# Latent attention's entry: sums placed inside projection units, key copies on one engine, accumulator banks dealt by position

### Which function is being tuned?

```python
def mla_mixer(h, w_dqkv, q_norm, w_uq, kv_norm, w_ukv, w_o, cos, sin):
    a = h @ w_dqkv                                     # 1024 -> 384 + 256 + 32
    c_q, c_kv, k_rope = jnp.split(a, [384, 640], axis=-1)
    c_q = rmsnorm(c_q, q_norm)
    c_kv = rmsnorm(c_kv, kv_norm)
    q = (c_q @ w_uq).reshape(B, L, 16, 96)             # 64 plain, 32 rotary
    q = jnp.concatenate([q[..., :64], apply_rope(q[..., 64:], cos, sin)], axis=-1)
    kv = (c_kv @ w_ukv).reshape(B, L, 16, 64 + 64)
    k_nope, v = jnp.split(kv, [64], axis=-1)
    k_rope = apply_rope(k_rope[:, :, None, :], cos, sin)   # one rotary key for all heads
    k = jnp.concatenate([k_nope, broadcast(k_rope)], axis=-1)
    # per block of 128 queries: softmax(q k^T * scale + causal mask) v, then @ w_o
```

### Which lines change?

- The column sum that gives the norm `rn` goes from the end of unit 1 to inside unit 2 (ahead of its sixth of eight tiles).
- The query squares' column sum goes into unit 5 (ahead of its third tile), into another pair of banks. DVE turns it into `ms` ahead of the last square addition, ACT's root of it comes ahead of a weight split, and DVE's three steps that refine it come ahead of the rotary key and write to `ct` straight away.
- The key and value sums come right after unit 5 without the wait for its result to be read; the five single-column sums go to bank 0 of pair 0. The first two jobs no longer wait for `kvms`.
- All eight copies of the rotary key into `k8` are made by ACT; before, DVE made four.
- Jobs are dealt to banks by a table; a job waits for the job that last had its bank. Before, the first eleven went round eight banks and all later ones took one and the same bank.
- Head 1's scores come ahead of the last of the four jobs between; DVE scales out those jobs between head 0's probabilities instead of ahead of them all.

```diff
--- before.py
+++ after.py
@@ -1871,13 +1871,23 @@
     JOBS = FIRST_JOBS + PRE_JOBS + [job for x in range(len(SEQ)) for job in JOB_AT[x]]
     job_summed.declare(*[(j.kind, j.at) for j in JOBS if not j.last])
     job_read.declare(*[(j.kind, j.at) for j in JOBS if not j.last])
-    JOB_BANKS = [PS[1][:, 1, :], PS[2][:, 0, :], PS[2][:, 1, :], PS[0][:, 0, :], PS[0][:, 1, :], PS[1][:, 0, :], PS[3][:, 0, :],
-                 PS[3][:, 1, :]]
+    JOB_BANKS = [(2, 0), (2, 1), (0, 0), (0, 1), (1, 0), (1, 1), (3, 0), (3, 1), (2, 0), (2, 1), (1, 1),
+                 (3, 0), (3, 1), (2, 0), (2, 1)]
+    LATE_BANK = (1, 1)
     KEY_BANK = 6
 
+    def bank_at(at):
+        return JOB_BANKS[at] if at < len(JOB_BANKS) else LATE_BANK
+
     def job_bank(job):
+        pair, c = bank_at(JOBS.index(job))
+        return PS[pair][:, c, :]
+
+    def job_ahead(job):
+
         at = JOBS.index(job)
-        return JOB_BANKS[at % len(JOB_BANKS)] if at < len(FIRST_JOBS) else JOB_BANKS[0]
+        same = [i for i in range(at) if bank_at(i) == bank_at(at)]
+        return JOBS[same[-1]] if same else None
 
     def job_wait(eng, job, n, signal, unit_signal):
         if job.last:
@@ -1960,9 +1970,10 @@
                 o.append(("ol",) + evac_at(x))
         return o + [("ol", PAIRS - 1, 0)]
 
-    pe_m.declare("sums", "dup", *pe_mla_order())
+    pe_m.declare("qsum", "sums", "dup", *pe_mla_order())
     act_m.declare(*[(a, t) for t in range(5) for a in ("chi", "csq")], "qsd", "kvsd", "krope", *act_mla_order())
-    dve_m.declare(*[(a, t) for t in range(5) for a in ("clo", "cacc")], "kr", "qms", "kvms", "krope", "ct", "rkv", "masks",
+    dve_m.declare(*[(a, t) for t in range(4) for a in ("clo", "cacc")], ("clo", 4), "qms", ("cacc", 4), "kr", "ct", "kvms",
+                  "rkv", "masks",
                   *dve_mla_order())
 
     def latent(t):
@@ -1986,40 +1997,53 @@
                 pe.wait_ge(norm_ms, S_FIN + 1)
             if j == 3:
                 pe.wait_ge(norm_ms, S_MLA + 1)
-            pe_unit(pe, n + j, 0, FLAT[n + j], lambda k: hi(k, 2), lambda k: lo(k, 2), outs_of((n + j) % 4, 2),
-                    (lambda k: pe.wait_ge(x_lo, KD * D_MLA + k + 1)) if j == 0 else None)
+
+            def ready(k, j=j):
+                if j == 0:
+                    pe.wait_ge(x_lo, KD * D_MLA + k + 1)
+                if j == 2 and k == 5:
+                    pe_norm(pe, S_MLA, (n + 3) % 4, 2).then_inc(norm_sum, 1)
+                if j == 5 and k == 2:
+                    pe.wait_ge(unit_read, n + 4)
+                    dve_m.wait(pe, ("cacc", 2))
+                    for ps, c, w in outs_of(0, 2):
+                        ins = nc.tensor.matmul(ps, ones, acc[:, c:c + w], start=True, stop=True)
+                    pe_m.inc(ins, "qsum")
+
+            pe_unit(pe, n + j, 0, FLAT[n + j], lambda k: hi(k, 2), lambda k: lo(k, 2), outs_of((n + j) % 4, 2), ready)
             if j == 0:
                 pe.wait_ge(unit_read, n)
                 pe_norm(pe, S_FIN, (n + 2) % 4, 1).then_inc(norm_sum, 1)
-            if j == 1:
-                pe_norm(pe, S_MLA, (n + 3) % 4, 2).then_inc(norm_sum, 1)
+        pe.wait_ge(unit_read, n + 5)
+        dve_m.wait(pe, ("cacc", 4))
+        for ps, c, w in outs_of(1, 2):
+            nc.tensor.matmul(ps, ones, r_kv[:, c:c + w], start=True, stop=True)
+        pe.wait_ge(mla_zero, 1)
+        dve_m.wait(pe, "qms")
+        for j in range(5):
+            ins = nc.tensor.matmul(PS[0][:, 0, j:j + 1], r_kv[:, j * P:(j + 1) * P], ones[:, 0:1], start=True, stop=True)
+        pe_m.inc(ins, "sums")
         n += 6
-        pe.wait_ge(unit_read, n)
-        dve_m.wait(pe, ("cacc", 4))
-        for pair, src in ((0, acc), (1, r_kv)):
-            for ps, c, w in outs_of(pair, 2):
-                nc.tensor.matmul(ps, ones, src[:, c:c + w], start=True, stop=True)
-        pe.wait_ge(mla_zero, 1)
-        for j in range(5):
-            ins = nc.tensor.matmul(PS[2][:, 0, j:j + 1], r_kv[:, j * P:(j + 1) * P], ones[:, 0:1], start=True, stop=True)
-        pe_m.inc(ins, "sums")
         dve_m.wait(pe, "kr")
         for ps, c, w in outs_of(3, 2):
             ins = nc.tensor.matmul(ps, const[NOPE:, C_DUP:C_DUP + P], q4[NOPE:, 1, c:c + w], start=True, stop=True)
         pe_m.inc(ins, "dup")
-        dve_m.wait(pe, "kvms")
+        pe.wait_ge(unit_read, n)
         for i, job in enumerate(FIRST_JOBS):
+            if i == 2:
+                dve_m.wait(pe, "kvms")
             if i == KEY_BANK:
-                dve_m.wait(pe, "krope")
                 act_m.wait(pe, "krope")
             pe_job(pe, n, job)
         dve_m.wait(pe, "masks")
         for g in range(2):
             pe_scores(pe, n, 0, g)
-        for job in PRE_JOBS:
+        for job in PRE_JOBS[:3]:
             pe_job(pe, n, job)
         for g in range(2):
             pe_scores(pe, n, 1, g)
+        pe_job(pe, n, PRE_JOBS[3])
+        job_wait(pe, PRE_JOBS[3], n, job_read, unit_read)
         for x in range(len(SEQ)):
             pe_turn(pe, x)
             if scores_at(x):
@@ -2056,10 +2080,9 @@
                 signal=ks[-1] == KD - 1, wait=ks[0] == 0, ks=ks)
 
     def pe_job(pe, n, job):
-        at = JOBS.index(job)
-        before = at - (len(JOB_BANKS) if at < len(FIRST_JOBS) else 1)
-        if before >= 0:
-            job_wait(pe, JOBS[before], n, job_read, unit_read)
+        ahead = job_ahead(job)
+        if ahead:
+            job_wait(pe, ahead, n, job_read, unit_read)
         m = n + job.unit
         pe.wait_ge(lo_done, 2 * (m + 1))
         s, bank = m % SPLIT, job_bank(job)
@@ -2171,15 +2194,14 @@
             if t >= 2:
                 dve_m.wait(act, ("cacc", t - 2))
             act_m.inc(nc.scalar.activation(sq[:, t % 2, 0:S2], cq[:, t % 3, :], ACT.Square), ("csq", t))
-        hi_to(act, n + 7)
         dve_m.wait(act, "qms")
         act_m.inc(act_rsqrt(act, sd[:, 0:S2], ms[:, 0:S2]), "qsd")
+        hi_to(act, n + 7)
         dve_m.wait(act, "kvms")
         act_m.inc(act_rsqrt(act, kv_sd, kv_ms), "kvsd")
         n += 6
-        hi_to(act, n + 1)
-        dve_m.wait(act, "krope")
-        for i in range(4, 8):
+        pe_m.wait(act, "dup")
+        for i in range(8):
             ins = nc.scalar.activation(two(k8[NOPE:, i, :]), PS[3][NOPE:, :, 0:CW], ACT.Copy)
         act_m.inc(ins, "krope")
         act_rsqrt(act, fin_rn[:, :], fin_ms).then_inc(fin_sd, 1)
@@ -2236,30 +2258,26 @@
             h, l, g, a, at = latent(t)
             act_m.wait(dve, ("chi", t))
             dve_m.inc(nc.vector.scalar_tensor_tensor(l, cq[:, t % 3, :], g, h.bitcast(F32), ALU.mult, ALU.subtract), ("clo", t))
+            if t == 4:
+                pe_m.wait(dve, "qsum")
+                dve_m.inc(nc.vector.tensor_scalar(two(ms[:, 0:S2]), psv(0, 2), 1.0 / QL, EPS, ALU.mult, ALU.add), "qms")
             act_m.wait(dve, ("csq", t))
             if at == 0:
                 dve_m.inc(nc.vector.tensor_copy(a[:, 0:S2], sq[:, t % 2, 0:S2]), ("cacc", t))
             else:
                 dve_m.wait(dve, ("cacc", t - 1))
                 dve_m.inc(nc.vector.tensor_tensor(a[:, 0:S2], a[:, 0:S2], sq[:, t % 2, 0:S2], ALU.add), ("cacc", t))
+        rope = const[:, C_ROPE:C_ROPE + S2]
+        act_m.wait(dve, "qsd")
+        newton(link, ct[:, :], ms[:, 0:S2], rt[:, 0:S2], sd[:, 0:S2])
         dve.wait_ge(unit_summed, n + 6)
-        rope = const[:, C_ROPE:C_ROPE + S2]
         nc.vector.tensor_tensor(two(q4[:, 0, :]), psv((n + 5) % 4, 2), two(R), ALU.mult).then_inc(unit_read, 1)
         dve.wait_ge(unit_read, n + 6)
         dve_m.inc(nc.vector.tensor_tensor(q4[:, 1, :], q4[:, 0, :], rope, ALU.mult), "kr")
+        dve_m.inc(nc.vector.scalar_tensor_tensor(ct[:, :], rope, MLA_SCALE, ct[:, :], ALU.mult, ALU.mult), "ct")
         pe_m.wait(dve, "sums")
-        dve_m.inc(nc.vector.tensor_scalar(two(ms[:, 0:S2]), psv(0, 2), 1.0 / QL, EPS, ALU.mult, ALU.add), "qms")
         link(nc.vector.tensor_scalar(two(kv_ms[:, 0:S2]), psv(1, 2), 1.0 / KVL, EPS, ALU.mult, ALU.add))
-        dve_m.inc(nc.vector.tensor_scalar(kv_ms[:, S2:S2 + 5], PS[2][:, 0, 0:5], 1.0 / KVL, EPS, ALU.mult, ALU.add), "kvms")
-        pe_m.wait(dve, "dup")
-        for i in range(4):
-            ins = nc.vector.tensor_copy(two(k8[NOPE:, i, :]), PS[3][NOPE:, :, 0:CW])
-            if i < 3:
-                link(ins)
-        dve_m.inc(ins, "krope")
-        act_m.wait(dve, "qsd")
-        newton(link, rn[:, 0:S2], ms[:, 0:S2], rt[:, 0:S2], sd[:, 0:S2])
-        dve_m.inc(nc.vector.scalar_tensor_tensor(ct[:, :], rope, MLA_SCALE, rn[:, 0:S2], ALU.mult, ALU.mult), "ct")
+        dve_m.inc(nc.vector.tensor_scalar(kv_ms[:, S2:S2 + 5], PS[0][:, 0, 0:5], 1.0 / KVL, EPS, ALU.mult, ALU.add), "kvms")
         act_m.wait(dve, "kvsd")
         w = S2 + 5
         newton(link, r_kv[:, 0:w], kv_ms, rt[:, 0:w], kv_sd, lambda ins: dve_m.inc(ins, "rkv"))
@@ -2286,12 +2304,17 @@
 
         for j in GROUPS[0] + GROUPS[1]:
             maximum(0, j)
-        for job in PRE_JOBS:
```

(12 more changed lines are left out.)

### What did one profiled run look like?

How to read it: one execution, slowest core, us unless ns; L and a number is a source line. 1 busy time by engine, 2 the same in 40 slices (tenths; PEclk the granted TensorE clock), 3 DMA queues, 4 the chain that set the end, 5 groups by cost and what they waited for, 6 DMA issues and landing times.

```text
span 2392.2 us, 36000 instructions
## 1 busy us (share of the span) xinstructions
PE 2288.1 (96%) x14127; PEld 2010.3 (84%) x14127; DVE 1090.5 (46%) x1583; ACT 863.3 (36%) x1620; POOL 984.4 (41%) x751
## 2 busy tenths in 40 slices
PE   8999999999998999999989999799999968999999
PEld 6888887788886788888787879799999948999999
DVE  4313135546523432222466652662635487626254
ACT  4323234332433332222443543442423344424243
POOL 3544454541572454544441113244444412444443
PEclk9999999998999999999999999899999979999999
DMA  5333323231241233333310111133332211233322
GB/s 150 92 97 97 94 85 103 73 88 47 86 150 53 71 96 91 96 97 90 95 54 25 33 36 53 54 93 92 88 89 87 80 38 53 88 89 94 92 82 69
DMA packets 355686, 193.61 MB, mean 81 GB/s; under 512 B 7358, under 2 KB 350035, under 8 KB 355555
## 3 DMA queue, kind: packets, MB, share of 16 engines
q1 hardware_dynamic: 355026, 190.61, 27.3%
q10 hardware_dynamic: 528, 1.19, 0.2%
HBM read 189.67 MB, written 2.10 MB: 80 GB/s over the span
## 4 chain that ended last, share of the span: by engine, by line
PE 86%; DVE 9%; ACT 2%; issue 1%; DMA 0%; POOL 0%; DVEq 0%; SPq 0%; ACTq 0%
PE PS L558 24%; PE PS L560 24%; PE PS L562 24%; PE PS L2080 2%; PE PS L580 2%; PE PS L2098 1%; PE PS L2134 1%; PE PS L2152 1%; DVE u_conv L936 1%; PE PS L1654 1%; PE PS L1292 1%; PE PS L1293 1%; PE PS L1294 1%; PE PS L2072 1%; ACT w_hi L498 1%
## 5 line engine op out<-in xcount | busy, mean ns | idle before, releaser
L485 POOL TENSOR_TENSOR w_lo<-raw,w_hi 128x512 fp32r<-128x512 f32 (+4 forms) x743 | 980.4, 1342 | 1386.0 <-ACT w_hi L498 1386.0
L498 ACT ACTIVATE w_hi<-raw 128x512 fp32r<-128x512 f32 (+4 forms) x743 | 412.7, 603 | 915.6 <-PE PS L562 844.2
L558 PE MATMUL PS<-XHI,w_hi 128*128 128x264 f32 (+2 forms) x2280 | 599.0, 321 | 26.7 <-DVE XLO L658 22.6
L560 PE MATMUL PS<-XLO,w_hi 128*128 128x264 f32 (+2 forms) x2280 | 590.8, 317 | 0.0
L562 PE MATMUL PS<-XHI,w_lo 128*128 128x264 f32 (+2 forms) x2280 | 589.2, 317 | 0.0
L558 PEld LDWEIGHTS PS<-XHI,w_hi 128*128 128x128 f32 x2280 | 379.3, 190 | 64.1 <-issue 27.7
L560 PEld LDWEIGHTS PS<-XLO,w_hi 128*128 128x128 f32 x2280 | 377.3, 190 | 29.8 <-issue 2.2
L562 PEld LDWEIGHTS PS<-XHI,w_lo 128*128 128x128 f32 x2280 | 378.3, 190 | 28.0
L558 PE MATMUL PS<-h_hi,w_hi 128*128 128x512 f32 (+2 forms) x1056 | 281.6, 321 | 2.9 <-DVE h_lo L949 2.7
L560 PE MATMUL PS<-h_lo,w_hi 128*128 128x512 f32 (+2 forms) x1056 | 281.7, 321 | 0.0
L562 PE MATMUL PS<-h_hi,w_lo 128*128 128x512 f32 (+2 forms) x1056 | 281.4, 321 | 0.0
(11 more groups left out here) (315 smaller groups left out, 2692.2 us busy)
## 6 DMA issues: line engine op xcount, KB each, us to landing
raw<-in_ffn_w_up SPq DMA_DIRECT2D x132, 512.0 KB, 3.8
raw<-in_ffn_w_down SPq DMA_DIRECT2D x64, 512.0 KB, 4.0
raw<-in_ffn_w_gate SPq DMA_DIRECT2D x44, 512.0 KB, 3.9
raw<-in_w_in SPq DMA_DIRECT2D x25, 512.0 KB, 3.8
raw<-in_ffn_w_down SPq DMA_DIRECT2D x32, 384.0 KB, 3.4
raw<-in_xattn_w_kv SPq DMA_DIRECT2D x16, 512.0 KB, 3.7
raw<-in_w_out SPq DMA_DIRECT2D x8, 512.0 KB, 3.9
raw<-in_xattn_w_q SPq DMA_DIRECT2D x8, 512.0 KB, 3.8
```

The source lines that it names most:

```text
L485: ins = nc.gpsimd.tensor_tensor(d, r, h.bitcast(F32), ALU.subtract)
L498: ins = nc.scalar.activation(d, r, ACT.Copy)
L558: nc.tensor.matmul(ps, wh, ahi(k)[:, c:c + w], start=(k == 0), stop=False)
L560: nc.tensor.matmul(ps, wh, alo(k)[:, c:c + w], start=False, stop=False)
```

### What were the times without the change?

| what | value |
|---|---|
| time, median of 3 runs | 2392.45 us (2390.38 to 2392.84) |
| profiled execution: its own time / its span | 2394.08 us / 2392.2 us |
| PE busy | 2288.1 us, 96% |
| PEld busy | 2010.3 us, 84% |
| DVE busy | 1090.5 us, 46% |
| ACT busy | 863.3 us, 36% |
| POOL busy | 984.4 us, 41% |
| chain of waits by engine | PE 86%, DVE 9%, ACT 2%, issue 1% |
| mean granted clock | 0.98 of full speed |
| latent attention's last projection ends, turns begin | 1240.35 us, 1274.45 us |

### What did the forecast say?

PE was taken to bound the program almost everywhere, but to follow DVE's chain at the latent attention's start. About 5.4 us to head 0's scores and about 4 us more gave about 9.5 us: 2383.0 us, 2379.0 to 2388.0 (8 in 10).

### What happened to the run time?

New time over old: 0.9969, so close to no change.

| | before | changed |
|---|---|---|
| median, us | 2396.1 | 2388.6 |
| lowest to highest, us | 2390.38 to 2403.61 (12 runs) | 2380.5 to 2392.59 (12 runs) |
| profiled execution, span us | 2392.2 | 2378.7 |
| PE busy, us | 2288.1 | 2279.7 |
| ACT busy, us | 863.3 | 865.7 |

The ratio is 0.9969, with a 95% interval of 0.9956 to 0.9982. Of 2396.1 us that is 7.4 us less, and anything from 4.3 to 10.5 us. Nine more runs of the kernel before (twelve in all) put its median 3.65 us above the 2392.45 us of the three runs known ahead.

A forecast was written before the change was run, and what follows sets the result against it.

The forecast's parts named there:

- the first wait: PE's 3.3 us wait for the squares behind `rn`; forecast to go, since unit 2 starts without the sum.
- I expect little of it to stay: Little gain from removing the 3.3 us wait for squares: about 3 us of idle time moves ahead of unit 4.
- DVE loses 2.95 us of key copies: DVE's chain: copies go, query scale done earlier, first read from 1255.55 to about 1250.2 us, head 0's scores 5.4 us sooner.
- About 4 us more: Head 0's scores to head 1's first turn: three 0.5 us bank waits and most of a 2.2 us wait go.
- Together about 9.5 us: Whole gain: scores about 5.4 us sooner plus about 4 us up to head 1's turn, nothing behind taking it back.
- the two terms of the sum: Head 0's scores about 5.4 us sooner, and about 4 us more from there to head 1's first turn.
- lowers PE's clock as the one at 1214.26 us did: Strongest way to end slower or equal: the stall ahead of unit 4 lowers PE's clock and ACT's copies end late; about 2391 us.
- late key copies: Same case: ACT's eight copies hold the key jobs, reads come only 2 us sooner, head 1's turn waits for the last read.

### Why was the prediction right in kind, and its number too low?

The prediction was 2383.0 us (2379.0 to 2388.0), 9.5 us below the 2392.45 us then known. Measured were 2388.6 us against 2396.1 us: 7.4 us less, with 4.3 to 10.5 us inside the interval. The direction held and most waits moved as forecast, but the number lay 5.6 us too low and the upper bound 0.6 us. Two terms of the sum failed: the 2392.45 us that it starts from, which was 3.65 us too low, and the gain, which took as certain what the granted clock gives in one execution and not in another. Below, "stage" is the stretch from the column sum ahead of unit 1 of the latent attention to the end of its last values, and "clock lost" is the missing part of the granted clock times the length of the window it is read from. A unit is one loaded block of weights, a job fills one PSUM bank with a projection, and a head's turn is the transposition of its probabilities on PE.

- **The level.** The three runs of before sat at the low end: twelve have a median 3.65 us higher. That is 3.65 of the 5.6 us. Slow and quick runs of one kernel differ in the mean granted clock: of 31 later runs of before, the quickest took 2386.61 us at 0.984 and the slowest 2403.28 us at 0.975. Much of that lies far from the change: in eight traces the code ahead of it, which is the same in all, took from 1200.6 to 1213.8 us, and from 500 to 640 us the clock was 0.94 in one of them and 0.87 in another. Where in the first three runs the clock was better is not known. A range of 9 us around three runs was too narrow.
- **Of the first wait "I expect little of it to stay", since the idle time moves ahead of unit 4: right.** There were 3.3 us of waiting for the squares and there are 3.1 us of waiting for a weight's low part. With the column sum for the norm put back at the end of unit 1 and all else changed, the kernel took 2387.87 us, not to be told from the changed kernel's 2388.6 and 2387.4 us.
- **"DVE loses 2.95 us of key copies", so the jobs are read sooner and head 0's scores start 5.4 us sooner: wrong in the reason, and right in size in one trace of two.** The scores started 5.3 us sooner in the first trace of the changed kernel, but only 1.8 us in the second, which had a granted clock of 0.96 and then 0.83 ahead of them. And with the four copies back on DVE they started only 0.25 us later, and the time did not rise (2388.02 us, six runs, with an interval 0.37% wide). Two things hide the copies: with them on ACT, DVE idles 1.4 us for ACT's root anyway, and PE reaches the value jobs only 3.1 us behind the first read. The room comes from the early sums and the early query scale. With these and the copies all as before, PE waited 2.6 us for the first read again, and the scores came 4.6 us later than in the changed kernel's first trace and 1.2 us later than in its second. The time of that kernel (2389.34 us) is too close to the changed one's to confirm it, so this part stands on traces alone.
- **"About 4 us more" from head 0's scores to head 1's turn: 2.9 us.** The stretch fell from 16.3 us to 13.4 us, and it was 13.4 or 13.5 us in all five traces that have the new order and no added matmuls. The waits that the prediction counted there, three of 0.5 us and "most of" 2.2 us, come to 3.7 us at most. The wait before the turn did not vanish: 0.5 us for the last job's read and 0.9 us for the probabilities are left. Putting this order and the shared bank back brought 16.3 us again. That kernel took 2390.9 us, 3.5 us more than the changed one by the medians and 5.8 us by the ratios to the kernel before, the largest loss of any part undone. It is the part whose worth the times themselves show best.
- **"Together about 9.5 us", the step that failed in the gain.** Nothing behind the stage took anything back: the rest of the program takes 940.2 us before and 940.0 and 940.2 us in two traces of the changed kernel. That the stage was 9.9 us shorter in the first trace is partly luck. Head 1's first turn came 8.2 us sooner there, where the two terms of the sum give 9.4 us, and 1.7 us more were won behind it, where the clock was 0.91 before and 1.00 in that trace, which the sum did not count. In that trace the clock stayed whole, while the trace of before had lost 5.2 us of clock in the stage; the times read from it had that loss in them, and the sum took it as won for good. A second trace of the changed kernel lost 6.8 us of clock in the stage and took 5.2 us longer, so it was only 4.6 us shorter than before. The prediction named this ("lowers PE's clock as the one at 1214.26 us did") but made it a rare case beside late key copies, when the second trace shows it without them. The measured 7.4 us lies between the 4.6 and 9.9 us.

So the main cause of the measured gain is that PE's long waits for DVE went: 2.6 us ahead of the value jobs, 2.2 us ahead of head 1's turn and three of 0.5 us for the shared bank, 6.4 us in all, with about 1.4 us of new waits around the last job set against them. All of PE's waits from the sum ahead of unit 1 to the first turns come to 11.9 us before and to 7.5 and 6.7 us in the two traces of the changed kernel. The half clock comes on top in some executions and not in others. As an estimate, charge each lost us of clock with the 5.24/6.8 = 0.77 us that the two traces of the changed kernel show. Without clock lost the stage would then take 243.9 us before and 238.1 us changed, 5.8 us less; with the old order of jobs and scores 241.3 us, with the sums, query scale and key copies as before 242.0 us, and with the norm's sum back in its place 237.8 us.

The two levels of the clock are 1.2 and 2.4 GHz. In the same 20 us of one program the granted clock was 0.83 in one execution and 1.00 in another. The Trainium skill says on the page "TensorE: Matmul & The Clock Gate", in the section "What's actually happening", that how many matmuls run at the lower clock at a kernel's start differs from run to run of one kernel. The traces here show the like in the middle of a kernel.

Open is whether the waits that are left bring the clock down. With matmuls whose results are thrown away put into them, no clock was lost, but the stage lost none in two traces without such matmuls either, and the median (2386.45 us, 6 runs) does not decide.

### What carries over to other kernels?

When a wait vanishes, follow the producer behind it: if that engine's own chain sets the pace, as DVE's splits and squares did here, the idle time moves to the next thing that chain feeds. Count time at half clock in a single trace as a chance and not as a term, and take the level and the range from a dozen runs when the change is worth half a per cent. Before moving work off an engine, look at how long the consumer takes to reach what the engine makes; work moved inside that room brings nothing.

### What did the runs show of the hardware?

Beside POOL's weight splits, DVE's operations between SBUF tiles took longer, and the new order ran into it. The rotary key's product on DVE took 0.71 us before, where it started 0.55 us ahead of POOL's split:

```profile
1241.13 0.71 DVE L2249 TENSOR_TENSOR q<-q,const 128x528 f32<-128x528 f32 x1
...
1241.68 2.51 POOL L485 TENSOR_TENSOR w_lo<-raw,w_hi 128x512 fp32r<-128x512 f32 x2 [2.90 <-ACT w_hi L498]
```

In the changed kernel it took 1.76 us, and the query scale behind it 1.77 us:

```profile
1237.42 1.76 DVE L2276 TENSOR_TENSOR q<-q,const 128x528 f32<-128x528 f32 x1
1239.10 1.77 DVE L2277 SCALAR_TENSOR_TENSOR ct<-const,ct 128x528 f32<-128x528 f32 x1
```

POOL's row of the same stretch:

```profile
1237.35 2.95 POOL L485 TENSOR_TENSOR w_lo<-raw,w_hi 128x512 fp32r<-128x512 f32 x2 [4.32 <-ACT w_hi L498]
```

PE waited 1.3 us for the first of the two. The mask's conversion went the other way: 1.30 us before, beside a weight split, and 0.23 us in the changed kernel, beside none.

```profile
1253.87 1.30 DVE L2267 CAST mask_r<-const 128x128 fp32r<-128x128 f32 x1
```

```profile
1245.34 0.23 DVE L2285 CAST mask_r<-const 128x128 fp32r<-128x128 f32 x1
```

This was not in the prediction. The Trainium skill's page "SBUF — State Buffer", section "SBUF: two separate sides", describes a pair of ports that DVE and GpSimd share as a lock held for a whole instruction; 1.76 us against 0.71 us, starting within 0.1 us of POOL's, agrees with that.
